# Two value rows in each of 32 attention steps instead of 2.2 in 28 and 0.6 in 4

**Profile.** The page is one execution under the profiler, slowest core; times in us unless marked ns, Lnnn a source line. Parts: engine busy times, 40 slices in busy tenths (PEclk is TensorE's granted clock), DMA queues, the critical chain, the costliest instruction groups (busy, mean ns, idle before and its releaser), DMA issues.

```text
span 1704.9 us, 21564 instructions
## 1 busy us (share of the span) xinstructions
PE 1612.9 (95%) x8540; PEld 982.7 (58%) x8540; DVE 865.1 (51%) x1640; ACT 420.4 (25%) x1112; POOL 316.0 (19%) x332
## 2 busy tenths in 40 slices
PE   5999989999999799998888998999999999989998
PEld 3554455446777466565555666457777777744443
DVE  3447799999893978875357453223232232310011
ACT  2131313001103455553466350101111111100010
POOL 2100000010003766752576600000000000000000
PEclk9999998999999999998799999999999999999999
DMA  6521114142314687877668615311221221111200
GB/s 181 203 75 63 50 59 142 59 183 81 125 76 184 218 330 267 322 278 230 179 199 286 206 44 194 98 50 62 75 74 50 72 77 50 50 62 49 67 24 32
DMA packets 87541, 218.36 MB, mean 128 GB/s; under 512 B 13320, under 2 KB 37264, under 8 KB 83440
## 3 DMA queue, kind: packets, MB, share of 16 engines
q0 software_dynamic: 26864, 116.66, 20.0%
q1 hardware_dynamic: 60578, 100.33, 18.0%
HBM read 199.99 MB, written 16.84 MB: 127 GB/s over the span
## 4 chain that ended last, share of the span: by engine, by line
PE 85%; DVE 7%; ACT 3%; DMA 2%; issue 2%; POOL 1%; DVEq 0%; SPq 0%; ACTq 0%
PE PS L647 13%; PE PS L2176 13%; PE PS L2221 11%; PE PS L2204 8%; PE PS L698 8%; PE PS L2153 4%; PE PS L766 4%; PE PS L1116 3%; PE PS L1050 2%; PE PS L1696 2%; PE PS L1578 2%; PE PS L2130 2%; PE PS L1678 2%; PE PS L1652 1%; PE PS L1613 1%
## 5 line engine op out<-in xcount | busy, mean ns | idle before, releaser
L647 PE MATMUL PS<-mem 128*128 128x512 f32 (+3 forms) x580 | 234.3, 560 | 0.0
L2176 PE MATMUL PS<-mem 128*128 128x376 f32 x704 | 231.7, 481 | 0.0
L2221 PE MATMUL PS<-mem 128*128 128x512 f32 (+1 forms) x440 | 192.1, 599 | 1.4 <-DVE mem L2400 1.4
L2176 PEld LDWEIGHTS PS<-mem 128*128 128x128 f32 x704 | 131.0, 189 | 79.3
L647 PEld LDWEIGHTS PS<-mem 128*128 128x128 f32 (+1 forms) x580 | 100.5, 186 | 120.1 <-issue 119.9
L1933 POOL DMA_INDIRECT mem<-in_cache_dsa_k,mem x128 | 136.3, 1065 | 149.0 <-issue 135.2
L2221 PEld LDWEIGHTS PS<-mem 128*128 128x128 f32 (+1 forms) x440 | 80.6, 184 | 112.3 <-issue 110.7
L1933 POOL DMA_INDIRECT mem<-in_cache_dsa_v,mem x128 | 123.5, 965 | 92.5 <-PE PS L1678 51.8
L2204 PE MATMUL PS<-mem 128*128 128x216 f32 x704 | 135.8, 345 | 0.0
L2204 PEld LDWEIGHTS PS<-mem 128*128 128x128 f32 x704 | 129.2, 189 | 10.7
L2381 DVE TENSOR_SCALAR mem<-mem 128x528 f32<-128x528 f32 x22 | 12.2, 555 | 238.7 <-ACT mem L2284 238.7
(11 more groups left out here) (332 smaller groups left out, 2011.4 us busy)
## 6 DMA issues: line engine op xcount, KB each, us to landing
mem<-in_w_in SPq DMA_DIRECT2D x10, 2048.0 KB, 8.2
mem<-in_w_ffn_g SPq DMA_DIRECT2D x11, 1024.0 KB, 5.3
mem<-in_w_ffn_u SPq DMA_DIRECT2D x11, 1024.0 KB, 5.3
mem<-in_w_ffn_d SPq DMA_DIRECT2D x10, 1024.0 KB, 5.0
tmp_gates<-mem SPq DMA_DIRECT2D x16, 296.0 KB, 2.1
mem<-tmp_gates SPq DMA_DIRECT2D x16, 296.0 KB, 4.2
mem<-in_w_o SPq DMA_DIRECT2D x2, 2048.0 KB, 10.9
mem<-in_x_prompt SPq DMA_DIRECT2D x6, 512.0 KB, 12.3
```

Of the source, the lines that this page charges most:

```text
L647: ins = pe.matmul(PS[0:n, b[bank], out_at:out_at + width], left[:, k, cols], w[:, k, at:at + width], start=k == 0, stop=k == k_range - 1)
L2176: pe.matmul(PS[:, 3 * (f % 2) + j, 0:UP_A], w[:, k, :], h2T[:, k, 0:UP_A], start=k == 0, stop=k == KD - 1)
L2221: return pe.matmul(PS[0:TW[m], (5 * n + m) % 8, :], upT[:, f, token_cols(m)], w[:, i, :], start=f == 0, stop=f == NF - 1)
```

**Old kernel.**

| what | value |
| --- | --- |
| time, median of 3 runs | 1702.06 us (1699.32 to 1702.97) |
| the profiled execution | 1706.72 us, span 1704.9 us |
| TensorE busy, share of the span | 1612.9 us, 95% |
| VectorE, ScalarE, GpSimd | 51%, 25%, 19% |
| the chain that ended last | 85% TensorE, 7% VectorE, 3% ScalarE, 2% DMA |
| 855 to 875 us: TensorE busy, granted clock | 14.58 of 20 us, 0.83 |
| 1000 to 1015 us: TensorE busy, granted clock | 15.00 of 15 us, 1.00 |

**Reference program.**

```python
def dsa_attend(q, q_pos, k_sel, v_sel, idx):
    s = jnp.einsum('bqhd,bqshd->bhqs', q, k_sel).astype(jnp.float32) * DSA_SCALE
    valid = idx <= q_pos[None, :, None]
    s = jnp.where(valid[:, None], s, NEG_INF)
    p = jax.nn.softmax(s, axis=-1).astype(v_sel.dtype)
    o = jnp.einsum('bhqs,bqshd->bqhd', p, v_sel)     # the value rows
    ...
```

**Change tried.** Step weights: the four steps of ("b", 2) get the weight 7 like the others, where they had 2; the four of ("b", 3) keep 0. Order: the tokens of a step that stand behind one with q % 4 = 3 go to the end of the step, behind the weighing and the turns.

```diff
-        v_cost = [{("b", 2): 2, ("b", 3): 0}.get(x[0:2], 7) for x in pairs_p]
+        v_cost = [{("b", 3): 0}.get(x[0:2], 7) for x in pairs_p]
...
-                pe_order += [("v", (q,)) for q in range(NS) if v_step[q] == n]
+                rows_n = [q for q in range(NS) if v_step[q] == n]
+                first = next((i + 1 for i, q in enumerate(rows_n) if q % 4 == 3), len(rows_n))
+                pe_order += [("v", (q,)) for q in rows_n[:first]]
             if n >= 2:
                 pe_order.append(("weigh", pairs_p[n - 2]))
             for i in index_at.get(n, []):
                 pe_order.append(("score", i))
             if 1 <= n < len(pairs_p) + 1:
                 pe_order += [("turn", g) for g in heads_of(pairs_p[n - 1])]
+            if x:
+                pe_order += [("v", (q,)) for q in rows_n[first:]]
```

**After the run.** New time over old: 0.9898, so faster.

| | before | changed |
| --- | --- | --- |
| time, median (4 runs each) | 1702.51 us | 1684.30 us (1683.01 to 1685.28) |
| ratio, with its 95% interval | | 0.9898 (0.9882 to 0.9913) |
| profiled execution, its span | 1706.72 us, 1704.9 us | 1683.54 us, 1681.7 us |
| attention stage, first score group to first product of the merge | 815.92 to 1029.86, 213.94 us | 809.82 to 1006.82, 197.00 us |

What follows compares the result with a forecast made beforehand. The prediction took the attention stage as bound by a nearly full TensorE, stopped 15.6 us by ScalarE's copy; about 10 us of waits and 3 us of slow matmuls gave 1702 - 13 = 1689 us, 1682 to 1699 in 8 of 10 cases.

Steps and rivals of the forecast that it cites:

- the waits for this copy: Attention stage: TensorE's eight stops for ScalarE's copy, 15.6 us in total, have other work put in front of them.
- the slow matmuls: Attention stage, behind the waits: some 0.9 us in each slow score group, about 3 us taken in all.
- the reordering does nothing beside the new weights: Attention stage: with two rows a step the part moved behind the turns is empty; the new weights alone do the work.
- the split of the sum: Attention stage: about 10 us gained from waits and 3 us from slow matmuls, 13 us off 1702.
- half of each wait in the steps with the first top-k picks: Attention stage: VectorE idled only 1.55 us behind a 2.94 us wait, so such a step pair gives half.
- the reason: Steps with top-k picks: not all of the wait comes through, because VectorE follows at once.
- The rival: Faster attention stage: GpSimd's row gathers, about 2.4 us a row, hold TensorE, time stays 1702 us; same 0.08.

**Why the prediction was right, and where its sum was wrong.**

**The main cause.** TensorE stood still for 15.6 us in eight waits, between a fourth value row and the next row in the same step, until ScalarE had copied the four sums out of their PSUM bank, and it ran slowly for a while after the longer ones. After the change the waits for this copy are 1.7 us, as forecast: the row that must wait now has the weighing, the turns and the next scores in front of it. Three runs show that this wait, and not the spread of the rows over the steps, moves most of the time. With the new order alone, on the old weights, the kernel took 0.9941 of the time before, 0.59% of the 1.02%. With the even spread shifted by a single row, so that all 15 groups of four rows meet the wait, it took 1.0153 of it. And with the waits of the kernel before filled by useless transposes, the copy coming no earlier, it took 0.9970: that part is the slow matmuls alone.

**Which half of the diff works.** The forecast that the reordering does nothing beside the new weights holds: with exactly two rows a step, a fourth row is always the last of its step, nothing stands behind it, and the kernel before with the new weights alone gives the same instructions in the same order on every engine as the changed kernel. This follows from the code; it was not run. The gain of the change is that of the weights. The two lines are still not equal: on the old weights the order alone brings only part, since a row at the end of its own step waits for exponentials of that same step, and three waits of about 2 us remain in the steps with top-k picks. The weights put the next step's scores in between as well. With the order alone the stage is 5.4 us longer than in the changed kernel, 3.4 us of it idle time and 2.0 us slower matmuls. The waits that are longer there are those for the copy, 6.0 us instead of 1.7, and for gathered rows, 4.5 us instead of 2.6; whether the second comes from the extra row that some steps have there was not tried.

**The time.** Forecast were 1689 us, measured 1684.3. The failed step is the split of the sum, 10 us of waits and 3 us of slow matmuls. The stage shows 7.7 us less idle time and 9.2 us less busy time for the same matmuls. That the total came within 5 us is in part luck: one term was 2.3 us too large and the other 6.2 us too small.

- The term that was off by most is the slow matmuls: 9.2 us and not 3. I had priced one score group behind a wait, 1.91 us instead of 1.03, and not all that runs until the clock comes back. Two score groups of the same size show two levels of about 1 to 2, the 1.2 and 2.4 GHz of the granted clock; the stretch of steps 5 to 9 had a granted clock of 0.78 before and 1.00 after. The filled waits show it: with the copy no earlier but TensorE at work, the clock of the stage rose from 0.93 to 0.98 and its own matmuls took 184.1 us instead of 193.1. One slow group at least stands behind no wait: eight matmuls at 947.89 us of the kernel before took 4.34 us instead of 2.79, and 4.41 us with the waits filled.
- The Trainium skill, page "TensorE: Matmul & The Clock Gate", section "What's actually happening", says that "the default state is throttled, and activity releases the throttle"; its section "A second HAM failure mode: psum-queue depth-cycling" tells of a kernel whose short idle times between groups of matmuls cost it the clock. The runs agree: the clock of the stage was 0.89 with 31.1 us of waits for the copy, 0.93 with 15.6 us, 0.97 with 6.0 us (the order alone), and 0.99 with 1.7 us.
- The waits gave 7.7 us of idle time for 13.9 us of waits removed; 10 us had been taken, with half of each wait in the steps with the first top-k picks, because VectorE follows at once there, and all of it later. In steps 5 to 13 there had been three waits, 2.47, 2.94 and 2.94 us, and TensorE's idle time fell only from 30.55 + 22.60 - 22.20 - 22.03 = 8.9 us to 20.67 + 24.40 - 16.73 - 21.66 = 6.7 us: VectorE, with its picks, is now busy for 19.75 of 20.67 us in steps 5 to 9, and TensorE waits for its masks there. So the reason held, but about a quarter came back and not half. In steps 14 to 19 the idle time fell from 4.0 to 1.8 us, and those 1.8 us are one new wait for gathered rows; in 20 to 27 it fell from 3.2 us to none. The short waits that came instead, none over 1.8 us, did not pull the clock down.

**The rival.** GpSimd's gathers of the value rows were named as what might hold the faster stage. They show, but small: 2.6 us in two waits, the longer one of 1.8 us in step 19, where the branch weights are loaded at the same time (DMA share 0.85 in that stretch). At 1.25 us for half a row (0.95 us and 0.30 us to the next) GpSimd has little left: it waited for TensorE for 42.8 us in 13 waits, but 33.2 of them are the first wait, which ended at 813.00 us and lay mostly before the stage; only 9.6 us are left behind it.

**What to carry to other kernels.**

Where one engine fills a PSUM bank and another, working in order, empties it, look at what stands between the last write and the next one in the writer's list: here one step's border between them hid the copy, and the same spread shifted by one row, without that border, took 1.0153 of the time before instead of 0.9898. Price a wait of TensorE twice: its idle time, and the slow matmuls behind it, which in this stage cost more (9.2 us) than the idle time that came back (7.7 us). A test for the second part is to fill the wait with useless matmuls and read the granted clock: here it rose from 0.93 to 0.98.

**What the runs showed of the hardware.**

In the kernel before, each of the five waits of 1.93 to 2.94 us for the copy was followed by some microseconds of matmuls at down to half speed, and none of the three waits of 1.08 us was directly. In the changed kernel, with no wait over 1.8 us, the clock of the stage was 0.99. But the length of a wait alone does not decide. The first two lines below are of the kernel before: a wait of 2.11 us, and the weighing group (L1652) behind it in 1.95 us. The next two are of the kernel with the spread shifted by one row: the same wait, and the same group in 1.10 us. In the last line, of the kernel before, eight matmuls take 4.34 us where the same shape took 2.79 us at 931.53 us; the granted clock was 0.63 from 947.89 to 952.16 us, although TensorE had been busy without a break, at 1.00, from 936.51 to 947.37 us. What decides besides the wait was not tried.

```profile
922.54 0.63 PE L1678 MATMUL PS<-mem 128*8 128x128 f32 x16 [2.11 <-ACT mem L1779]
...
923.68 1.95 PE L1652 MATMUL PS<-mem 128*64 128x128 f32 x16
```

```profile
938.70 0.62 PE L1678 MATMUL PS<-mem 128*8 128x128 f32 x16 [2.11 <-ACT mem L1779]
...
939.84 1.10 PE L1652 MATMUL PS<-mem 128*64 128x128 f32 x16
```

```profile
947.89 4.34 PE L1696 MATMUL PS<-mem 128*128 128x376 f32 x8
```

Eleven microseconds of transposes whose results nobody reads, put into the waits, made the kernel 0.30% faster.
